# Weights of different lengths in a ring, and row swaps between loads, in a four-layer transformer kernel

**Profile.** The page is one execution under the profiler, slowest core; times in us unless marked ns, Lnnn a source line. Parts: engine busy times, 40 slices in busy tenths (PEclk is TensorE's granted clock), DMA queues, the critical chain, the costliest instruction groups (busy, mean ns, idle before and its releaser), DMA issues.

```text
span 3014.8 us, 37078 instructions
## 1 busy us (share of the span) xinstructions
PE 2859.0 (95%) x14390; PEld 2409.7 (80%) x14390; DVE 1738.0 (58%) x2575; ACT 1188.2 (39%) x1780; POOL 0.2 (0%) x4
## 2 busy tenths in 40 slices
PE   5999889999999888999999999889999998899999
PEld 4998789999999756777888876568888765578887
DVE  5755747654673444446546568756455588665463
ACT  3225533321332365434424345553233454543231
POOL 0000000000000000000000000000000000000000
PEclk9999999999999989999999999999999999999999
DMA  7531023333331121012322232022223221123223
GB/s 272 197 105 36 1 67 126 126 122 111 124 124 65 41 56 37 1 54 87 104 89 98 98 95 64 25 73 95 102 91 107 94 75 41 39 91 103 93 98 105
DMA packets 75822, 266.18 MB, mean 88 GB/s; under 512 B 9728, under 2 KB 13440, under 8 KB 74752
## 3 DMA queue, kind: packets, MB, share of 16 engines
q1 hardware_dynamic: 75648, 263.82, 26.2%
HBM read 253.55 MB, written 2.10 MB: 85 GB/s over the span
## 4 chain that ended last, share of the span: by engine, by line
PE 82%; DVE 6%; ACT 5%; issue 4%; DMA 3%; SPq 0%; DVEq 0%; ACTq 0%
PE psum L614 71%; ACT temps L1162 3%; DVE arena L1611 2%; DVE row_stats L1611 2%; DMA w_raw<-in_weights 2%; PE psum L912 2%; PE psum L1112 1%; ACT arena L1162 1%; DMA arena<-in_ada_first 1%; PE psum L920 1%; PE psum L1086 1%; PE psum L940 1%; ACT w_hi L1162 1%; DVE square_sum L1611 1%; DVE temps L1611 1%
## 5 line engine op out<-in xcount | busy, mean ns | idle before, releaser
L614 PE MATMUL psum<-arena_r,w_hi 128*128 128x512 f32 (+1 forms) x7640 | 2087.8, 372 | 31.0 <-DVE arena_r L1611 23.1
L614 PEld LDWEIGHTS psum<-arena_r,w_hi 128*128 128x128 f32 x7640 | 1392.5, 189 | 243.1 <-issue 70.5
L614 PE MATMUL psum<-arena_r,w_lo 128*128 128x512 f32 (+1 forms) x3820 | 1263.8, 367 | 0.0
L1611 DVE TENSOR_TENSOR w_lo<-w_raw,w_hi 128x1024 fp32r<-128x1024 f32 (+4 forms) x383 | 456.6, 1192 | 598.2 <-ACT w_hi L1162 597.5
L614 PEld LDWEIGHTS psum<-arena_r,w_lo 128*128 128x128 f32 x3820 | 708.7, 189 | 85.2
L1162 ACT ACTIVATE w_hi<-w_raw 128x1024 fp32r<-128x1024 f32 (+4 forms) x383 | 394.5, 1030 | 690.2 <-DMA w_raw<-in_weights 689.8
L1611 DVE SCALAR_TENSOR_TENSOR temps<-psum,vectors,temps 128x511 f32<-128x511 f32 (+1 forms) x264 | 162.0, 656 | 65.7 <-ACT temps L1162 63.6
L1162 ACT ACTIVATE temps<-temps 128x512 f32<-128x512 f32 (+2 forms) x203 | 133.0, 658 | 137.4 <-DVE temps L1611 135.2
L1162 ACT ACTIVATE arena<-psum 128x768 f32<-128x768 f32 (+1 forms) x132 | 95.0, 726 | 174.5 <-PE psum L1099 65.1
L1162 ACT ACTIVATE arena_r<-temps 128x512 fp32r<-128x512 f32 (+1 forms) x103 | 70.7, 686 | 153.8 <-DVE temps L1611 153.8
L1162 ACT ACTIVATE temps<-psum,vectors 128x768 f32<-128x768 f32 (+1 forms) x88 | 78.0, 886 | 103.2 <-PE psum L614 101.6
(11 more groups left out here) (177 smaller groups left out, 1995.3 us busy)
## 6 DMA issues: line engine op xcount, KB each, us to landing
w_raw<-in_weights SPq DMA_DIRECT2D x259, 512.0 KB, 3.3
w_raw<-in_weights SPq DMA_DIRECT2D x64, 704.0 KB, 4.0
arena<-in_ada SPq DMA_DIRECT2D x56, 512.0 KB, 3.6
modulation_weights<-in_ada SPq DMA_DIRECT2D x24, 512.0 KB, 3.6
arena<-in_ada_first SPq DMA_DIRECT2D x4, 2048.0 KB, 23.8
w_raw<-in_weights SPq DMA_DIRECT2D x32, 256.0 KB, 2.6
modulation_weights<-arena SPq DMA_DIRECT2D x120, 64.0 KB, 2.6
X<-in_xt SPq DMA_DIRECT2D x1, 3072.0 KB, 12.8
```

The costliest lines, as they stand in the source:

```text
L614: last = mm(lin_at(t, segs, slots, upper)[:, s:s + m], w[:, c], x(k, s, m), start=(k == 0 and a == 0), stop=(k == n_k - 1 and a == 2))
L1611: op(*args, **kw).then_inc(*C.out(signal))
```

**Old kernel.**

| | before |
|---|---|
| median of 3 runs | 3018.36 us (3014.86 to 3019.88) |
| profiled execution | 3016.54 us |
| its span | 3014.8 us |
| TensorE (PE) busy | 2859.0 us, 95% |
| VectorE (DVE) busy | 1738.0 us, 58% |
| ScalarE (ACT) busy | 1188.2 us, 39% |
| weight loads | 259 of 512 KB, 64 of 704 KB, 32 of 256 KB and smaller ones |
| swaps into `modulation_weights` | 120 of 64 KB, 2.6 us to landing |

**Reference program.**

```
def apply_axial_rope(x, cos, sin):            # first block, layer 2
    xr = x.astype(jnp.float32).reshape(*x.shape[:-1], 2, 2, ROPE_FREQS)
    x1, x2 = xr[..., 0, :], xr[..., 1, :]
    out = jnp.stack([x1 * cos - x2 * sin, x1 * sin + x2 * cos], axis=-2)
...
    q = split_norm((rmsnorm(c_q, q_lora_norm) @ w_uq).reshape(B, L, MLA_HEADS, MLA_QK), q_norm)
    q = jnp.concatenate([q[..., :MLA_NOPE], apply_axial_rope(q[..., MLA_NOPE:], *rope)], axis=-1)
...
def apply_rope(x, cos, sin):                  # second block, both layers
    x1, x2 = jnp.split(x.astype(jnp.float32), 2, axis=-1)
    return jnp.concatenate([x1 * c - x2 * s, x2 * c + x1 * s], axis=-1).astype(x.dtype)
...
        qa = apply_rope(rmsnorm_2(qa.reshape(B, S, SWA_Q_HEADS, HEAD_DIM), qn_a[l]), cos_a, sin_a)
```

**Change tried.** The three equal places become one ring of the same size (33 blocks), in which each tile takes its own length and starts at 0 again where it would not fit; up to six landings may be outstanding. A load waits for the last tile whose place it overlaps, or for the tile six back. Columns are reordered on the host so that rotation partners lie on neighbouring partitions, and a swap is two copies of every second partition, not four of 32. In the MLA layer the swaps move to every second load and the turns to steps 8, 10, 12 and 14, the key part's to step 6. In the last two layers the swap stands behind the load one later. The square sum ahead of their feed-forward part moves from step k = 3 to k = 6.

```diff
-N_SLOT = 3
+RING = 3 * SLOT
+N_IN = 6
...
+        PLACE, FREED = [], []
+        for t, k in enumerate(ROWS):
+            at = PLACE[-1] + ROWS[t - 1] * P if t else 0
+            if at + k * P > RING:
+                at = 0
+            under = [u + 1 for u in range(t) if PLACE[u] < at + k * P and PLACE[u] + ROWS[u] * P > at]
+            PLACE.append(at)
+            FREED.append(max([t - N_IN + 1, *under[-1:]]))
...
-            return RAW[:, t % N_SLOT * SLOT:t % N_SLOT * SLOT + ROWS[t] * P]
+            return RAW[:, PLACE[t]:PLACE[t] + ROWS[t] * P]
...
-        MLA_ROPES, ROPES, ROPE_LAG = 5, 13, 4
+        MLA_ROPES, ROPES, ROPE_AT = 5, 13, (8, 10, 12, 14)
...
-                if t >= N_SLOT:
-                    sp.wait_ge(sems["lin_done"], t - N_SLOT + 1)
+                if FREED[t] > 0:
+                    sp.wait_ge(sems["lin_done"], FREED[t])
...
-            def swap_halves(to, dst, landed):
-
-                for b in range(4):
-                    other = 32 * (b ^ 1)
-                    sp.dma_start(to[32 * b:32 * b + 32, :], AF[other:other + 32, dst:dst + NX]).then_inc(*C.out(landed, 16))
+            def swap_rows(to, dst, landed):
+
+                for row in range(2):
+                    sp.dma_start(to[row:P:2, :], AF[1 - row:P:2, dst:dst + NX]).then_inc(*C.out(landed, 16))
...
-                n = t - MLA_T - 4
+                n = t - MLA_T - 7
                 if n == 0:
                     sp.wait_ge(sems["kpe_made"], 1)
...
-                if 0 <= n < 4:
-                    swap(mla[n]["rope"], n + 1, n)
+                if n in (1, 3, 5, 7):
+                    swap(mla[n // 2]["rope"], n // 2 + 1, n // 2)
                 for l in range(2):
-                    n = t - SECOND_T[l] - 5
+                    n = t - SECOND_T[l] - 6
...
-                    linear(1, segs, hi, lo, "free_v", 4, progress("raw_done", 8), between=lambda k: norm_sum(segs) if k == 3 else None)
+                    linear(1, segs, hi, lo, "free_v", 4, progress("raw_done", 8), between=lambda k: norm_sum(segs) if k == 6 else None)
...
-                    if n >= ROPE_LAG and specs[n - ROPE_LAG].get("rope") is not None:
-                        rotate(specs[n - ROPE_LAG]["rope"])
+                    if n in ROPE_AT:
+                        rotate(specs[ROPE_AT.index(n)]["rope"])
...
-                if n == ROPE_LAG:
+                if n == 6:
                     dve.wait_ge(*C.next("pc_dma", 16))
                     rotate(KPE0, True)
```

More of the change, by code:

```diff
@@ L64, in constants, with rotary @@
     gla[:, PC_BWD:PC_BWD + P] = i[:, None] >= i[None, :]
-    def rotary(half, angle):
+    def rotary(angle):
         t = np.zeros((P, PC), np.float32)
         two = np.concatenate([angle, angle]).astype(np.float64)
-        sign = np.where(np.arange(P) % (2 * half) < half, -1.0, 1.0)[:, None]
+        sign = np.where(i % 2 == 0, -1.0, 1.0)[:, None]
         t[:, PC_COS:PC_COS + NX] = np.cos(two)
@@ L77, in constants @@
     inv = (np.float32(10000.0) ** (-np.arange(16, dtype=np.float32) / np.float32(16))).astype(np.float32)
-    where = np.where((f // 16 % 2)[:, None] == 0, (tok // 64)[None, :], (tok % 64)[None, :]).astype(np.float32)
-    axial = rotary(32, where * inv[f % 16][:, None])
+    where = np.where((f // 32)[:, None] == 0, (tok // 64)[None, :], (tok % 64)[None, :]).astype(np.float32)
+    axial = rotary(where * inv[f % 32 // 2][:, None])
     inv2 = (np.float32(1.0) / np.float32(10000.0) ** (np.arange(0, 64, 2, dtype=np.float32) / np.float32(64))).astype(np.float32)
-    plain = rotary(32, tok.astype(np.float32)[None, :] * inv2[f % 32][:, None])
+    plain = rotary(tok.astype(np.float32)[None, :] * inv2[f // 2][:, None])
     plain[:, PC_MASK:PC_MASK + P] = np.where(i[None, :] >= i[:, None], 0.0, -1e30)
@@ L127, in two, with paired, second_columns @@
     return np.concatenate([w[:, c0:c0 + 64], w[:, c1:c1 + 64]], axis=1)
-def halves_apart(w):
+def paired(w, half):
     n = w.shape[0]
-    return w.reshape(n, -1, 2, 2, 16).transpose(0, 1, 3, 2, 4).reshape(n, -1)
+    return w.reshape(n, -1, 2, half).transpose(0, 1, 3, 2).reshape(n, -1)
+def second_columns(w, m):
+    return columns(w, m * P) if m == 5 or m > 13 else paired(columns(w, m * P), 32)
 def apart(a, b):
@@ L159, in weight_tiles @@
     t += [(8, P, lambda g, c=m * P: columns(g["mla_w_down"][0], c)) for m in range(5)]
-    t += [(8, P, lambda g: halves_apart(two(g["mla_w_down"][0], 640, 640)))]
-    t += [(3, P, lambda g, c=j * 384 + 128: halves_apart(two(g["mla_w_uq"][0], c, c + 192))) for j in range(4)]
+    t += [(8, P, lambda g: paired(two(g["mla_w_down"][0], 640, 640), 16))]
+    t += [(3, P, lambda g, c=j * 384 + 128: paired(two(g["mla_w_uq"][0], c, c + 192), 16)) for j in range(4)]
     t += [(3, P, lambda g, c=h * 192: columns(g["mla_w_uq"][0], c)) for h in range(8)]
@@ L166, in weight_tiles @@
     for l in range(2):
-        t += [(8, P, lambda g, l=l, c=j * 64: two(g["w_in_2"][l], c, c + 256)) for j in range(4)]
-        t += [(8, P, lambda g, l=l, c=m * P: columns(g["w_in_2"][l], c)) for m in range(4, 18)]
+        t += [(8, P, lambda g, l=l, c=j * 64: paired(two(g["w_in_2"][l], c, c + 256), 32)) for j in range(4)]
+        t += [(8, P, lambda g, l=l, m=m: second_columns(g["w_in_2"][l], m)) for m in range(4, 18)]
         for part in range(2):
@@ L206 @@
     ("kn_nope", 1, lambda g: g["mla_k_norm"][:, 0:128]),
-    ("qn_rope", 1, lambda g: halves_apart(twice(g["mla_q_norm"][:, 128:192]))),
-    ("kn_rope", 1, lambda g: halves_apart(twice(g["mla_k_norm"][:, 128:192]))),
+    ("qn_rope", 1, lambda g: paired(twice(g["mla_q_norm"][:, 128:192]), 16)),
+    ("kn_rope", 1, lambda g: paired(twice(g["mla_k_norm"][:, 128:192]), 16)),
     ("conv_w", 264, lambda g: g["ffn_conv_w"].reshape(-1, P)),
@@ L212 @@
     ("g_ffn", 16, lambda g: g["g_ffn_2"].reshape(-1, P)),
-    ("qn_a", 2, lambda g: twice(g["qn_a_2"])), ("kn_a", 2, lambda g: twice(g["kn_a_2"])),
-    ("qn_b", 2, lambda g: twice(g["qn_b_2"])), ("kn_b", 2, lambda g: twice(g["kn_b_2"])),
+    ("qn_a", 2, lambda g: paired(twice(g["qn_a_2"]), 32)), ("kn_a", 2, lambda g: paired(twice(g["kn_a_2"]), 32)),
+    ("qn_b", 2, lambda g: paired(twice(g["qn_b_2"]), 32)), ("kn_b", 2, lambda g: paired(twice(g["kn_b_2"]), 32)),
     ("lq1", 2, lambda g: padded(g["lq1_2"])), ("lk1", 2, lambda g: padded(g["lk1_2"])),
@@ L294, in build @@
         AF = as_loaded.enter_context(nc.sbuf_tensor("arena", [P, ARENA], F32))
-        RAW = as_loaded.enter_context(nc.sbuf_tensor("w_raw", [P, N_SLOT * SLOT], F32))
+        RAW = as_loaded.enter_context(nc.sbuf_tensor("w_raw", [P, RING], F32))
         as_loaded.close()
         AR = sb("arena_r", [P, ARENA], F32R)
-        WL = sb("w_lo", [P, N_SLOT * SLOT], F32R)
-        WH = sb("w_hi", [P, N_SLOT * SLOT], F32R)
+        WL = sb("w_lo", [P, RING], F32R)
+        WH = sb("w_hi", [P, RING], F32R)
         X = sb("X", [P, DT, NT])
@@ L356, in raw @@
         def raw(t):
-            return RAW[:, t % N_SLOT * SLOT:t % N_SLOT * SLOT + ROWS[t] * P]
+            return RAW[:, PLACE[t]:PLACE[t] + ROWS[t] * P]
         def w_hi(t):
-            return WH[:, t % N_SLOT * SLOT:t % N_SLOT * SLOT + ROWS[t] * P]
+            return WH[:, PLACE[t]:PLACE[t] + ROWS[t] * P]
         def w_lo(t):
-            return WL[:, t % N_SLOT * SLOT:t % N_SLOT * SLOT + ROWS[t] * P]
+            return WL[:, PLACE[t]:PLACE[t] + ROWS[t] * P]
         def f_(start, size):
@@ L409, in build @@
         QA0, KA0, VA0, QB0, KB0, VB0, PT2, E2 = 8192, 10240, 10752, 11264, 13312, 15360, 17408, 19456
-        names = """setup_dma x_dma pc_dma w_in0 w_in1 w_in2 ada_in0 ada_in1 ada_in2 ada_in3 rows_in rows_silu block_in0 block_in1 block_in2 block_in3 late_in0 late_in1 out_dma w2_dma
+        names = """setup_dma x_dma pc_dma w_in0 w_in1 w_in2 w_in3 w_in4 w_in5 ada_in0 ada_in1 ada_in2 ada_in3 rows_in rows_silu block_in0 block_in1 block_in2 block_in3 late_in0 late_in1 out_dma w2_dma
             ready act_own dve_own w_hi w_lo lin_done free_a free_v
@@ L510, in load @@
             def load(t):
-                if t >= N_SLOT:
-                    sp.wait_ge(sems["lin_done"], t - N_SLOT + 1)
+                if FREED[t] > 0:
+                    sp.wait_ge(sems["lin_done"], FREED[t])
                 src = weights[START[t]:START[t + 1]].rearrange("(p n) -> p n", p=P)
-                sp.dma_start(raw(t), src).then_inc(*C.out(f"w_in{t % N_SLOT}", 16))
+                sp.dma_start(raw(t), src).then_inc(*C.out(f"w_in{t % N_IN}", 16))
             sp.dma_start(CF[:, :], const[:, 0:C_FIX]).then_inc(*C.out("setup_dma", 16))
@@ L542, in swap @@
                     sp.wait_ge(sems["rope_made"], turned)
-                swap_halves(ROTATED[r], dst, f"rot_in{r}")
+                swap_rows(ROTATED[r], dst, f"rot_in{r}")
             def swap_for(t):
-                n = t - MLA_T - 4
+                n = t - MLA_T - 7
                 if n == 0:
                     sp.wait_ge(sems["kpe_made"], 1)
```

(12 more changed lines are left out.)

**Effect.** Change in run time: -0.36%.

| | before | after |
|---|---|---|
| median (7 runs each) | 3016.48 us | 3004.01 us (3001.70 to 3010.68) |
| ratio, with 95% interval | | 0.9964 (0.9954 to 0.9975) |
| profiled execution, its span | 3016.54, 3014.8 us | 3006.32, 3004.5 us |
| TensorE busy | 2859.0 us | 2858.3 us |
| VectorE, ScalarE busy | 1738.0, 1188.2 us | 1736.0, 1176.2 us |

The kernel is 12.5 us faster, less than half of the 28 us that were forecast, and outside the range (2977 to 3003).

The account below looks back on a forecast made before the run. The prediction took the kernel as bound by TensorE, busy 2859.0 of 3014.8 us. Its terms summed to 17 + 8 + 3 = 28 us, and 3018 - 28 = 2990 us, range 2977 to 3003.

Parts of the forecast that it names:

- Swaps, turns and loads of the MLA queries: Second layer's rotated-query projection: swap, turn and load loop every 10.6 us; ending that gains up to 20 us, 17 counted.
- ScalarE no longer waits for landings in the last two layers: Last two layers: ScalarE no longer waits about 3.8 us per landing; 4 us counted per layer, 8 in all.
- The norm sum three steps later: Norm sum at the seventh step, not the fourth, hides part of a 2.5 us wait; about 1.5 per layer, 3 us.
- The large feed-forward weights run with TensorE full, and nothing changes there.: Large feed-forward weights: TensorE is full there, so the change was claimed to alter nothing; no time counted.

**Why the prediction fell short.**

The forecast was 2990 us; measured were 3004.01 us. The main cause of the gap: the ring makes single weight loads late where the feed-forward parts switch from 1024-row to 1408-row weights. A load is called late here if it has to wait until the weight two ahead of it is used up, and not the one three ahead. With six starts in the ring moved so that no load is late, and nothing else changed, the kernel took 2989.23 us; with only eight late loads put into the kernel before, that went from 3017.2 to 3036.94 us.

- **Swaps, turns and loads of the MLA queries (forecast 17 us).** The forecast read a loop from the chain of waits: a swap holds the load behind it, the load holds the split, the split holds the turn, and the turn holds the next swap, 10.6 us a lap. That was right, and measured were 18.4 us. (What the forecast took for two swaps ahead of a load is one, issued as four copies in 2.41 us.) With three equal places kept, and swaps and turns spread, these queries gained the same 18.4 us; with only the ring put into the kernel before, they lost 0.5. So the new schedule of swaps and turns did it, and neither the ring nor the six landings were needed. No run parts the new places from the two copies that replaced the four; by an estimate from the 2.41 us, two copies fewer save some 1.2 of the 10.6 us of a lap, which would leave most to the places.
- **ScalarE no longer waits for landings in the last two layers (forecast 8 us).** These waits are gone, but the term was about twice too large: 4.2 us, with the whole change and with only the ring. TensorE's waits for VectorE there fell only from 7.0 to 5.5 us per layer, and VectorE stays busy 91.87 of 107 us. The 3.8 us that the forecast took for ScalarE's wait at a landing is what a whole load takes in the chain of waits (3.80 and 3.84 us at 1787.29 and 1809.32 us). ScalarE's own waits in the kernel before, in 1770:1880 us, were 10.5 us in eight, none over 1.9:

```profile
ACT w_hi L1162 <- DMA w_raw<-in_weights: 10.5, 8, 1.9
```

- **The norm sum three steps later (forecast 3 us, as part of a 2.5 us wait).** With the sum at its old step and only the ring added there is no gain. In the changed kernel the first weight of the part ends 2.3 us earlier in one of the last two layers and 0.6 in the other, 2.9 in all; with the starts moved it is 2.3 in both. The wait itself fell only from 2.5 to 1.8 us, about 0.7 per layer. The rest is clock: the kernel before has a stretch of 3.4 us at a granted 0.50 in both places (first line: one of them), the changed kernel still has one where it gained 0.6 (second line), and neither place has one where 2.3 were gained. The forecast counted no clock here, so that the size came out near is luck.

```profile
2009.80:2013.20 3.40, 3.40 (x6) 1.35 (x5) 1.03 (x2) 1.86 (x3) 0.00 (x0) 0.50 0.00 0
...
2639.80:2643.20 3.40, 3.40 (x7) 1.64 (x5) 0.26 (x1) 0.77 (x1) 0.00 (x0) 0.50 0.00 0
```

- **"The large feed-forward weights run with TensorE full, and nothing changes there."** This step failed, and it put at nothing what cost 19.8 us. The stretches are full, but the forecast looked at the steady run and not at the switch between two lengths. In a ring of 33 blocks the 11-block weight covers two 8-block ones, and the load then has to wait for the weight two ahead and not three. ScalarE takes its work in program order, and the split of that weight stands ahead of the last activations of the half. At one switch ScalarE idled 8.6 us at the landing where it had idled 3.1, and TensorE waited 4.7 us where it had not waited at all. The four switches where it mattered took 19.8 us longer. TensorE's waits make 13.1 us of that: 11.3 for activations and 1.8 for a late weight's own low part, against the kernel with moved starts. Much of the rest is clock: at three of the switches a stretch at a granted 0.50, the lower of the two levels (1.2 of 2.4 GHz), lies in or right behind the wait, and each lost about 2 us beyond its wait; the fourth, at full clock, lost 0.6. The longest of these stretches begins 2.3 us before TensorE takes up work again at 1665.92 us. Window of the kernel after:

```profile
1663.60:1670.40 6.80, 4.48 (x11) 3.51 (x12) 1.39 (x2) 0.78 (x2) 0.00 (x0) 0.50 0.27 80
```

Late loads that are the third and fourth long weight of a half (weights 87 and 88, 159 and 160, 377 and 378 of 383) move no weight's end by more than 0.25 us: no activation of the half stands behind their split. So in these runs a late load cost mostly where the engine that waited for it had other work behind it.

The Trainium skill says in "Perfetto Trace Analysis", section "Tensor Engine Instruction (MATMUL, LD_WEIGHTS)", that the execution queues of ScalarE and VectorE are strictly first in, first out. The trace agrees: ScalarE idled 8.63 us at one landing with the activation's steps behind it.

In the two traces the changed kernel is 10.3 us ahead (12.5 by the medians): 18.4 + 4.2 + 2.9 gained in the three places, 19.8 lost at the switches, and some 4.6 gained elsewhere, which no term held. With the late loads out the three sizes are 18.4 + 4.2 + 4.6 = 27.2 us against 28 forecast, and that kernel is 28.0 us below its before. That this sum agrees is in part luck, as one term was twice too large and another came mostly from the clock; the switch was the term that was missing.

**What to carry to other kernels.**

A ring of unequal pieces has to be judged at the places where the size changes. Before it is built, list for each load how many steps ahead its room comes free, and look for the minimum, not the mean: four short pieces in flight are of no use if the next long one has two. Where an engine works in order, a late input costs what stands behind it, so a load that must be late is placed where nothing does. And a queue that carries both loads and copies that wait for results forms loops; moving the copies and the work on them a few loads later, in half as many copies and without more buffers, brought 18.4 us here.

**What the runs showed of the hardware.**

Swaps of every second partition, 128 KB in one copy, took 3.3 us from issue to landing against 2.6 us for 64 KB in 32 neighbouring partitions, and two of them replaced four. TensorE's waits in the stretch with the rotated queries still fell from 17.7 to 4.0 us.

Small shifts moved the stretches at half clock about. At the beginning of the MLA attention the granted clock was 1.00 in the kernel before and 0.74 over 20 us with the new swaps and three equal places, and the attention up to the first weight behind it took 4.3 us longer though it was untouched. With only the eight late loads added it was 0.83 over 20 us (1176 to 1196 us), and 2.8 us longer. The Trainium skill, "TensorE: Matmul & The Clock Gate", section "What's actually happening", tells of two levels, 1.2 and 2.4 GHz, and an array that falls to the lower when idle; the trace agrees in that 0.50 was granted from within the 4.7 us wait until 4.5 us behind it. Why the attention ran slower in these two executions and not in the others stays open.
